# Less clearing at the start, and a new order of work in the recurrent mixers of a two-block kernel

## What was changed

- Only the rows of `xs_dram` from row 2048 on are cleared (1152 of 3200), and of `ys_dram` the rows 1792 to 2047 (256 of 1216). The gather of the expert results is bounded to the first 2048 rows.
- The projection of z, beta and alpha runs behind the scores of mLSTM head 0, into the part of `hm` that held q and k; ScalarE later moves three of its four tiles to their place, one after the other.
- The first four convolution blocks run ahead of the barrier on TensorE.
- In the delta net, level 0 of the next step stands between values and outputs, and its levels 1 and 2 and keep behind the gates, keys and queries of the step after; `solve` of step 0 stands ahead of VectorE's keys of step 1 instead of behind its queries.

```diff
--- before.py
+++ after.py
@@ -698,10 +698,9 @@
             even_part_out(E, i, t)
         if i == 0:
             s.wait_ge(K.rows_zero, 1)
-            per = 16
-            parts = (JOBS * SB - NO_ROW) // per
-            s.dma_start(K.ys_dram[NO_ROW:, :].rearrange("(p r) d -> p r d", r=per),
-                        m.zero[0:parts].unsqueeze(1).to_broadcast([parts, per, D])).then_inc(K.rows_stored, 16)
+            per = (NE * SB - NO_ROW) // P
+            s.dma_start(K.ys_dram[NO_ROW:NE * SB, :].rearrange("(p r) d -> p r d", r=per),
+                        m.zero.unsqueeze(1).to_broadcast([P, per, D])).then_inc(K.rows_stored, 16)
         if i == TURNED:
             copy_out(E, rope_out(m)[0:2 * RH])
             s.wait_ge(K.small_dve, 1)
@@ -1543,7 +1542,7 @@
         g.wait_ge(K.more_loaded[slot], 16 * PAIRS * (layer + 1))
     for t in range(T):
         for k in range(2):
-            g.indirect_dma_start(out=m.gathered[k][:, t, :], out_offset=None, in_=K.ys_dram,
+            g.indirect_dma_start(out=m.gathered[k][:, t, :], out_offset=None, in_=K.ys_dram[0:NE * SB, :],
                                  in_offset=bass.IndirectOffsetOnAxis(ap=m.low.bitcast(U32)[:, k, t:t + 1], axis=0)).then_inc(K.y_gathered[t], 16)
     g.wait_ge(K.more_used, 3 * PAIRS * (layer + 1) - 2)
     if layer == 0:
@@ -1590,8 +1589,8 @@
     g.wait_ge(K.rows_zero, 1)
     for r in range(RING):
         g.wait_ge(K.w_loaded[r], 16)
-    per = SLOTS // P
-    g.dma_start(K.xs_dram.rearrange("(p r) d -> p r d", r=per), m.zero.unsqueeze(1).to_broadcast([P, per, D])).then_inc(K.rows_cleared, 16)
+    per = (SLOTS - NE * SB) // P
+    g.dma_start(K.xs_dram[NE * SB:, :].rearrange("(p r) d -> p r d", r=per), m.zero.unsqueeze(1).to_broadcast([P, per, D])).then_inc(K.rows_cleared, 16)
     g.dma_start(K.image_dram.rearrange("r p d -> p r d"), m.zero.unsqueeze(1).to_broadcast([P, 10, D])).then_inc(K.images_cleared, 16)
     for _ in range(2):
         E.phase()
@@ -1801,6 +1800,8 @@
                 E.wait_bank(n)
                 E.filled(pe.matmul(E.bank(n), K.ident[0:4, h:h + 1].to_broadcast([4, P]), m.rows[0:4, dir, :],
                                    start=True, stop=True), n)
+        if h == 0:
+            pe_linear(E, K.xT, [C2_ZE])
         if h >= 1:
             b = (h - 1) % 2
             for dir in range(2):
@@ -1844,6 +1845,8 @@
                     w = m.W[:, b, dir, i, P * lo:P * hi]
                     ins = s.activation(w, w, ACT.Exp, scale=-1.0)
                 ins.then_inc(K.ml_exps, 1)
+        if h == 0:
+            copy_out(E, [(m.hm[:, t, 0:C2_ZE], lambda b: b[:, 0:C2_ZE], "act") for t in range(T)])
         if h >= 1:
             E.n += 2
 
@@ -1940,6 +1943,7 @@
 
     first = E.n
     exponents(0)
+    E.n += T
     v.wait_ge(K.ml_act, 4)
     L(v.tensor_scalar(m.ex, m.ex, 1.0, None, ALU.add))
     L(v.reciprocal(m.ex, m.ex))
@@ -1990,13 +1994,21 @@
 
     intra = lambda step: [(what, step, 0) for what in ("gates", "keys", "queries")]
     yield from intra(0) + intra(1)
+    yield from [("level", 0, level) for level in range(LEVELS)]
+    yield "keep", 0, 0
     for step in range(T):
-        yield from [("level", step, level) for level in range(LEVELS)]
-        yield from [("keep", step, 0), ("values", step, 0), ("outputs", step, 0)]
-        if step < T - 1:
+        later = step + 1 < T
+        yield "values", step, 0
+        if later:
+            yield "level", step + 1, 0
+        yield "outputs", step, 0
+        if later:
             yield "state", step, 0
         if step + 2 < T:
             yield from intra(step + 2)
+        if later:
+            yield from [("level", step + 1, level) for level in range(1, LEVELS)]
+            yield "keep", step + 1, 0
 
 
 def halves(ap, level, odd):
@@ -2007,7 +2019,7 @@
 
 def pe_gdn(E):
     K, m, pe = E.K, E.K.second, E.eng
-    for width in (512, 512, 128):
+    for i, width in enumerate((512, 512, 128)):
         w = pe_weights(E).rearrange("p (k n) -> p k n", k=KD)
         for c in range(width // P):
             n = E.take()
@@ -2016,6 +2028,8 @@
                 mm = pe.matmul(E.bank(n), w[:, k, P * c:P * c + P], K.xT[:, k, :], start=(k == 0), stop=(k == KD - 1))
             E.filled(mm, n)
         pe.drain().then_inc(K.w_used, 1)
+        if i == 0:
+            E.phase()
     for c in range(GCT):
         pe.wait_ge(K.conv_done, c + 1)
         pe_transposes(E, [[m.cout[:, c, P * t:P * t + P] for t in range(T)]])
@@ -2116,9 +2130,9 @@
 
 def act_gdn(E):
     K, m, s = E.K, E.K.second, E.eng
-    n0 = E.n
-    copy_out(E, linear_out(m.hz, [C2_ZE]))
-    E.wait_evacuated(n0, E.n)
+    for t in range(1, T):
+        s.activation(m.hz[:, t, :], m.hm[:, t, 0:C2_ZE], ACT.Copy).then_inc(K.z_moved, 1)
+        s.wait_ge(K.z_moved, t)
     for c in range(GCT):
         copy_out(E, [(m.cin[:, c, 2:S + 2], lambda b: b, "act")])
 
@@ -2168,9 +2182,7 @@
 def dve_gdn(E):
     K, m, v = E.K, E.K.second, E.eng
     L = E.link
-    n0 = E.n
-    copy_out(E, linear_out(m.hz, [C2_ZE]))
-    E.wait_evacuated(n0, E.n)
+    v.wait_ge(K.z_moved, T - 1)
     v.wait_ge(K.gd_loaded, 16 * K.GD_DMAS)
     v.memset(m.cin[:, :, 0:2], 0.0)
     L(v.memset(m.cin[:, :, S + 2:S + 4], 0.0))
@@ -2269,6 +2281,8 @@
             ins.then_inc(K.gd_operands, 1)
             v.wait_ge(K.gd_operands, step + 1)
         elif what == "keys":
+            if step == 1:
+                solve(E, 0)
             for gi, (dir, half) in enumerate(GROUPS):
                 n = E.take()
                 E.wait_filled(n)
@@ -2285,8 +2299,6 @@
             if step == 0:
                 for gi in range(4):
                     mask(0, gi)
-            if step == 1:
-                solve(E, 0)
         elif what == "level":
             E.n += 4
             k = step * LEVELS + level
@@ -2350,8 +2362,6 @@
     pe_linear(E, K.xT, ML_WIDTHS)
     E.phase()
     pe_mlstm(E)
-    pe_linear(E, K.xT, [C2_ZE])
-    E.phase()
     pe_gdn(E)
     E.phase()
     n0 = E.n
@@ -2897,6 +2907,7 @@
         K.gd_operands = sem("gd_operands")
         K.level_masked = sem("level_masked")
         K.z_gate = sem("z_gate")
+        K.z_moved = sem("z_moved")
         K.pool_step = sem("pool_step")
         K.images_cleared = sem("images_cleared")
         K.gd_ring_free = sem("gd_ring_free")
```

## The computation

```python
def mlstm_mixer(q, k, v, o_pre, i_pre, f_pre, i_bias, f_bias, norm_w):   # 4 heads of 64, both directions
...
    hs = head_rms((h_fwd + h_bwd).transpose(0, 2, 1, 3)).reshape(b, s, ML_WIDTH)
    out = hs * norm_w.astype(jnp.float32) * jax.nn.sigmoid(o_pre.astype(jnp.float32))

def gated_deltanet_mixer(q, k, v, z, beta_pre, alpha_pre, conv_w, a_log, dt_bias, norm_w):   # 6 heads of 64
    qkv = jax.nn.silu(centred_depthwise_conv(jnp.concatenate([q, k, v], axis=-1), conv_w))
...
    o = o * norm_w.astype(jnp.float32) * jax.nn.silu(z.astype(jnp.float32))

def gdn_direction(q, k, v, g, beta):     # one direction, chunk after chunk
...
    t = lax.linalg.triangular_solve(a + eye, jnp.broadcast_to(eye, a.shape), left_side=True, lower=True, unit_diagonal=True)
    u = jnp.einsum('bhnls,bhnse->bhnle', t, v * beta[..., None])
    wk = jnp.einsum('bhnls,bhnsd->bhnld', t, kb * jnp.exp(gc)[..., None])
...
    def step(state, xs):
        v_new = u_c - jnp.einsum('bhld,bhde->bhle', w_c, state)
        o = jnp.einsum('bhld,bhde->bhle', qd_c, state) + jnp.einsum('bhls,bhse->bhle', a_c, v_new)
        state = state * jnp.exp(gl_c)[..., None, None] + jnp.einsum('bhld,bhle->bhde', ks_c, v_new)
```

## The kernel as it stood

| what | before |
|---|---|
| time, median of 3 (range) | 3093.49 us (3093.23 to 3094.64) |
| the profiled execution: time, span | 3089.93 us, 3088.1 us |
| TensorE busy | 2762.7 us, 89% of the span |
| VectorE, ScalarE, GpSimd busy | 971.5, 391.1, 111.6 us |
| granted TensorE clock, mean | 0.923 |
| chain that ended last, by engine | TensorE 69%, DMA 11%, VectorE 10% |
| moved by DMA | 573.67 MB |
| granted clock from 1875 to 1915 us (mLSTM) | 0.50 |
| granted clock from 2109 to 2340 us (delta steps) | 0.79 |

### Profiler output for the unedited kernel

One profiled execution on the slowest core, in us unless ns is written; L12 is line 12 of the kernel. 1 busy time (PEld: TensorE's weight loads), 2 busy tenths in 40 slices (PEclk: granted clock), 3 DMA queues, 4 the chain that ended last, 5 costly groups with the idle time before them and its releaser, 6 DMA issues.

```text
span 3088.1 us, 29529 instructions
## 1 busy us (share of the span) xinstructions
PE 2762.7 (89%) x11772; PEld 1558.2 (50%) x11772; DVE 971.5 (31%) x2237; ACT 391.1 (13%) x778; POOL 111.6 (4%) x207
## 2 busy tenths in 40 slices
PE   7698979999998799999948989966998999999998
PEld 3346555444434454545424656456884465444443
DVE  0146342111135521212262416475423214101003
ACT  1023120000000100000000412031110011000000
POOL 1000000000010000000011000101200000000000
PEclk9898989999999899999979985977878999999999
DMA  9420169999991389999946020003113231121220
GB/s 345 173 82 3 34 241 420 429 428 428 427 419 43 150 351 429 428 428 428 427 173 130 1 78 1 15 12 69 36 24 136 78 126 42 67 82 58 78 82 27
DMA packets 128207, 573.67 MB, mean 186 GB/s; under 512 B 26224, under 2 KB 48991, under 8 KB 103412
## 3 DMA queue, kind: packets, MB, share of 16 engines
q1 hardware_dynamic: 109552, 505.27, 41.0%
q0 software_dynamic: 13312, 47.48, 4.8%
q10 hardware_dynamic: 5252, 19.66, 1.6%
HBM read 525.42 MB, written 46.97 MB: 185 GB/s over the span
## 4 chain that ended last, share of the span: by engine, by line
PE 69%; DMA 11%; DVE 10%; another core or an unknown queue 3%; issue 3%; PEld 1%; ACT 1%; POOL 0%; SPq 0%; PEldq 0%; DVEq 0%; POOLq 0%; ACTq 0%
PE products L992 11%; PE products L211 10%; PE products L2531 10%; DMA ring<-in_expert_w_up_dram 8%; PE products L2627 7%; PE products L981 6%; PE products L1011 5%; PE products L163 3%; PE products L607 2%; PE products L2016 2%; PE products L431 2%; PE products L414 2%; PE products L2085 1%; DMA arena<-in_expert_w_down_dram 1%
## 5 line engine op out<-in xcount | busy, mean ns | idle before, releaser
L211 PE MATMUL products<-ring,xT 128*128 128x512 f32 (+3 forms) x960 | 371.9, 549 | 14.5 <-DVE arena L178 8.2
L2531 PE MATMUL products<-xT,ring 128*128 128x512 f32 x640 | 281.9, 602 | 3.7 <-issue 2.1
L211 PEld LDWEIGHTS products<-ring,xT 128*128 128x128 f32 x960 | 176.0, 195 | 207.8 <-issue 197.6
L992 PE MATMUL products<-ring,arena 128*64 128x512 f32 x1056 | 240.2, 594 | 36.0 <-issue 18.3
L981 PEld LDWEIGHTS products<-arena 128*128 128x128 f32 x2048 | 236.7, 195 | 39.5 <-issue 24.3
L981 PE MATMUL products<-arena 128*128 128x128 f32 x2048 | 242.8, 280 | 14.5 <-DVE arena L1356 14.5
L1011 PE MATMUL products<-arena 128*64 128x512 f32 x544 | 230.2, 602 | 0.0
L992 PE MATMUL products<-arena 128*64 128x512 f32 x992 | 227.3, 595 | 1.3 <-DVE arena L1391 1.3
L2627 PE MATMUL products<-ring,arena 128*128 128x512 f32 x512 | 221.8, 594 | 2.9 <-DVE arena L2653 2.4
L1011 PE MATMUL products<-ring,arena 128*64 128x512 f32 x480 | 215.8, 603 | 6.5 <-DMA arena<-in_expert_w_down_dram 6.5
L163 PE MATMUL products<-ident,arena 128*128 128x128 f32 (+1 forms) x676 | 103.5, 319 | 119.4 <-DVE arena L284 36.4
(11 more groups left out here) (417 smaller groups left out, 2724.6 us busy)
## 6 DMA issues: line engine op xcount, KB each, us to landing
ring<-in_expert_w_gate_dram SPq DMA_DIRECT2D x34, 2048.0 KB, 16.3
arena<-in_expert_w_down_dram SPq DMA_DIRECT2D x34, 2048.0 KB, 18.1
ring<-in_expert_w_up_dram SPq DMA_DIRECT2D x32, 2048.0 KB, 21.5
arena<-in_expert_w_up_dram SPq DMA_DIRECT2D x32, 2048.0 KB, 18.0
arena<-in_expert_w_gate_dram SPq DMA_DIRECT2D x30, 2048.0 KB, 13.6
ring<-in_expert_w_down_dram SPq DMA_DIRECT2D x30, 2048.0 KB, 13.8
ring<-in_w_ff_dram SPq DMA_DIRECT2D x16, 2048.0 KB, 8.0
expert_rows<-arena ACTq DMA_DIRECT2D x28, 512.0 KB
```

The lines of the kernel that those rows point to most:

```text
L211: mm = E.eng.matmul(E.bank(n)[:, 0:width], xT[:, k, P * t:P * t + P], w[:, k, 0:width], start=(k == 0), stop=(k == KD - 1))
L992: out.append(E.eng.matmul(bank[SB * i:SB * i + SB, :], m.xsT[:, k, SB * u:SB * u + SB], w[:, k, :], start=(k == 0), stop=(k == KD - 1)))
L2531: mm = E.eng.matmul(E.bank(n)[:, 0:tokens], w[:, k, P * c:P * c + P], xT[:, k, :], start=(k == 0), stop=(k == KD - 1))
```

## Measured

New time over old: 0.9914, so faster.

| | before | changed |
|---|---|---|
| median (range) of 5 executions | 3093.72 us (3093.23 to 3098.65) | 3069.11 us (3059.18 to 3075.85) |
| the profiled execution, span | 3088.1 us | 3067.3 us |
| TensorE busy; granted clock, mean | 2762.7 us; 0.923 | 2765.7 us; 0.925 |
| moved by DMA | 573.67 MB | 561.35 MB |

The ratio is 0.9914, 95% interval 0.9891 to 0.9936: 24.6 us less by the medians. The changed kernel's executions spread over 17 us.

What follows compares the result with a forecast made beforehand. The prediction took TensorE to bound the kernel, standing still in the first stage for VectorE's rotary embedding, held by the clears. Its terms, -37 - 3 - 5 + 7 = -38 us, gave 3055 us, range 3041 to 3070 us.

Steps and rivals of the forecast that it cites:

- The clears: First stage: fewer cleared bytes let clears land near 100 us, removing 34.2 us idle and some 3 us slow start: -37 us.
- The z projection and the early convolution: mLSTM: z fills a 1.7 us idle stretch, may leave scores a higher clock; with the barrier hidden, -3 us, rather uncertain.
- the barrier hidden by convolution blocks: Before the convolution: early blocks hide TensorE's barrier; counted with the z projection's move in the -3 us.
- The early solve: Delta net, step 0: first solve no longer behind keys and queries taking VectorE about 5 us; TensorE waits for it: -5 us.
- The new order: Delta net: new waits in three steps, less some 5 us of hidden latency: about +7 us.
- The waits: Delta net: later keys and inverses wanted sooner make TensorE wait 3 to 6 us in each of three steps.
- the credit of 5 us for latency hidden behind level 0: Delta net: level 0 ahead of the outputs hides VectorE's latency, taking some 5 us off the new waits.

## Looking back

### Why the prediction was right in its direction and too large in its gain

**The main cause.** The kernel is faster because the clear of the expert results no longer holds VectorE at the start: window attention begins 38.5 us earlier. With the smaller clears alone the kernel took 3053.7 us against 3101.6 of before on that chip. The gain of the whole change, 24.6 us by the medians, is smaller than 38.5 because the new order of the delta net costs 14 us or more: put alone on the kernel before, it made 3115.3 us of 3101.6. The time of 3069.11 us lies 0.9 us inside the upper end of the forecast range, and executions spread over 17 us, so that it lies inside is in part luck.

**The clears: the size held, the cause was wrong.** I forecast 37 us; the stretch from the start to the window attention shortened by 38.5. But I took the block images, queued behind 12.8 MB of slots, for what VectorE waited for, because they took 77.1 us to land. They had been issued at 37.4 us, so they landed at 114.5, 32 us before VectorE began. VectorE was released at 146.5 us by the clear of the expert results, 76 partitions of 16 rows, which ended at 99 GB/s with the DMA engines 24% busy. Shrinking that clear alone brought 38.4 us; shrinking the slots alone, the larger mass, 25.7; and spreading the results' clear over 128 partitions, with 5.1 MB instead of 4.9, brought 39.6 us. That the size held was luck in two ways. The change gives the results' clear 128 partitions besides fewer bytes, which the prediction did not count on. And VectorE's start was forecast near 100 us and came at 67.1, but any start early enough serves: with 89.1 and with 104.1 us, in the runs with only the results' clear changed, TensorE did not wait either. The Trainium skill, "DMA: Bandwidth & Descriptors", section "Why a DMA increments its semaphore by 16 and not by 1", says that a transfer is spread over the largest number of engines up to 16 that divides the slowest dimension of both sides. By that rule 76 partitions would get 4 of 16 and 128 all 16; the trace agrees with its share of 0.24.

**The z projection and the early convolution: forecast -3 us, measured +2.6.** From the start of the mLSTM heads to the first level of the delta net 255.9 us pass instead of 258.3, which is 2.4 less, and the early solve gives 5.0 of them. In the other three traces with this code 252.4, 253.1 and 256.0 us pass, so the same difference comes out between -0.9 and +2.7; in none is it -3. The z projection behind the scores of head 0 did bring 4.4 us. The step that failed is "the barrier hidden by convolution blocks": they do fill TensorE's idle time (with the barrier put back TensorE waited 11.07 us at it, and the early blocks were worth 7), but they hold the barrier off for all engines, and behind it GpSimd fetches the convolution's weights. VectorE began its convolution 41 us after TensorE instead of 11, became the last, and from the first block to the first level 2.0 us more pass although the solve gives 5.0: 7.0 us lost, 4.5 of them in the wait for the last convolution, 1.6 in the slow start of the first four blocks. The rest, 0.9 us, was not traced.

**The early solve: forecast -5 us, measured -5.0.** The wait for the first inverse fell from 29.65 to 24.64 us, and was 24.63 us with the order undone and the early solve kept.

**The new order: forecast +7 us, measured +14.3, and +21.0 in a second trace.** The waits were forecast nearly right, 3 to 6 us in each of three steps; they were 2.7, 5.1 and 4.8 (second trace 3.2, 7.2 and 4.7). What failed is the credit of 5 us for latency hidden behind level 0. TensorE had no such latency to hide: its two waits for VectorE in steps 1 to 3, 2.6 us each, stand behind the keys and queries and stayed. And a term was missing: with levels 0 and 1 apart, both begin at the lower clock, where the 24 first products of a level take up to 5.5 us instead of 2.90 at the upper; over steps 1 to 3 that is 5.0 us more than before. Waits and slow starts together are 17.6 us, 3.3 more than the delta steps lost; where that came back was not traced. With the order undone in the changed kernel the delta steps fell from 245.2 to 230.0 us. With level 0 moved behind the outputs the waits were all but gone (0.50 us) and the steps took 235.9 us; of the 5.9 us over the old order, 4.2 are slow starts.

**The sum.** -37 - 3 - 5 + 7 = -38 us was forecast. In the traces it is -38.5 + 2.6 - 5.0 + 14.3 = -26.6 us in the stretches that the change touches and +5.8 us in the others, which is within what they vary by: one of them alone differed by 14.9 us between two traces of the changed kernel.

### What to carry to other kernels

Before counting the bytes of a late transfer, look at which one released the waiter and at the busy share of the DMA engines. Here one clear from 76 partitions ended alone at a share of 0.24, and writing it from 128 partitions, with more bytes, was enough. Work moved ahead of a barrier moves everybody's work behind it; look at what the other engines start there. And when an operation is put earlier, check when its slowest operand is ready: here the inverse takes 34 us from the storing of the keys (2132.16 us in step 2) to its use (2166.14), which the old order covered.

### What the runs showed of the hardware that was not expected

The same code can run at another clock in the same place. The window attention took 151.9 us at a granted clock of 0.83 in one trace of the changed kernel and 137.0 us at 0.92 in another. In both it began at the lower clock; in the first it rose some 9 us later, and there it fell once more behind a wait of 1.79 us, so that the same 40 products took 8.64 us instead of 4.58, while in the second it stayed up behind the same wait. These 15 us are as much as the whole new order costs, so a single whole time can't judge a change of that size here; the stretches of the trace can. The Trainium skill, "TensorE: Matmul & The Clock Gate", Part 1, says that the number of slow matmuls differs between runs of the same kernel; these traces agree.

A busy TensorE does not always get the upper clock. In the mLSTM of before it was busy for 78.9 of 80.6 us at a granted clock of 0.50, in products of 64 or 4 rows or of 65 columns; the z projection behind them got the upper one within some 2 us. With the z projection behind the scores of head 0, the next scores ran at the upper clock (3.69 us for 8 matmuls) and the ones after at the lower again (7.19).
